# A two-layer hybrid decoder trunk with experts: last pairs split, an output product moved, a refill in halves, a second queue

## The edit

The last group of the last layer brings units 4 and 5 in a transfer each (`n < 4`), with idle products ahead of unit 5. The output product `out2(1, 1)` comes before the transposes of x; the gain is multiplied into the router's weights, and three of four transposed copies are made by ScalarE, one by VectorE. The first refill of the ring (unit 0 of group 1) comes in halves, the first when the first half of unit 0's products is done; for this w1 and w3 units are laid out with the chunk outermost. From q = 2 on, except q = 4, ScalarE's queue brings the pairs that begin with units 2 and 8.

```diff
     if (l, q) == (DEPTH - 1, NQ - 1):
-        return n < SLOTS
+        return n < 4
...
+def by_scalar(l, q, n):
+    return n in (2, 8) and q >= 2 and q != X_AFTER + 1 and paired(l, q, n)
...
-LAST_IDLE = {4: (512, 512), 6: (512, 512, 512), 7: (512, 512, 512), "hid": (512,), "HIDT": (512,),
+LAST_IDLE = {4: (512, 512), 5: (512, 512), 6: (512, 512, 512), 7: (512, 512, 512), "hid": (512,), "HIDT": (512,),
...
+        def load_pair(eng, l, q, n):
+            i = RING_AT["moe", l, q, n]
+            both = ring[:, i % SLOTS:i % SLOTS + 2, :].rearrange("p u n -> p (u n)")
+            src = a["experts"][l, (q * MOE_UNITS + n) // 2].rearrange("p u n -> p (u n)")
+            eng.dma_start(both, src).then_inc(landed[i % SLOTS], 16)
...
+                if (q, n) == (1, 0):
+                    sp.wait_ge(first_half_used, at(first_half_used, l, 1))
+                    alone(sp)
+                    sp.dma_start(ring[:, i % SLOTS, 0:UNIT // 2], expert_unit(l, q, n)[:, 0:UNIT // 2]
+                                 ).then_inc(refill_in, 16)
+                    slot_free(i)
+                    sp.dma_start(ring[:, i % SLOTS, UNIT // 2:], expert_unit(l, q, n)[:, UNIT // 2:]
+                                 ).then_inc(landed[i % SLOTS], 16)
+                    return
+                if by_scalar(l, q, n):
+                    return
...
+                def load(k, group, unit):
+                    if s is first and group < NQ and by_scalar(l, group, unit):
...
+                        act.wait_ge(*used(s, n, k))
+                        alone(act)
+                        load_pair(act, l, group, unit)
+
+                load(4, q, 8)
                 act.wait_ge(*used(s, n, 4))
...
+                load(10, q + 1, 2)
                 last_part = len(column_parts(s, l, q)) - 1
...
-                for t in range(NT):
-                    act.wait_ge(X_ready, at(X_ready, l, NT + t + 1))
-                    square_x(2, t)
-                    rs_known(2, t)
+                act.wait_ge(X_ready, at(X_ready, l, NT + 1))
+                square_x(2, 0)
+                copy_x(0, 0)
+                copy_x(0, 1)
+                rs_known(2, 0)
+                act.wait_ge(X_ready, at(X_ready, l, NT + 2))
+                square_x(2, 1)
+                copy_x(1, 1)
+                rs_known(2, 1)
...
+                residual("out2", 0, 1)
                 dve.wait_ge(g3_in, 16)
-                residual("out2", 0, 1)
-                transposed_x("xT", g3[:, l, :], 0)
+                v.tensor_tensor(wr[:, :, :], wr[:, :, :], g3[:, l, :].unsqueeze(2).to_broadcast([P, KC, NG + NE]),
+                                ALU.mult).then_inc(wr_gained, 1)
                 residual("out2", 1, 1)
+                copy4(l, ("xT", 1, 0), HT[:, 1, 0:4, :])
...
                 take_logits(0)
-                transposed_x("xT", g3[:, l, :], 1)
                 choose_group(0)
...
+                    if (q, i) == (1, 0):
+                        pe.wait_ge(refill_in, at(refill_in, l, 16))
...
-                    u = landed_unit(i).rearrange("p (e c n) -> p e c n", e=QUAD, c=2)
+                    u = landed_unit(i).rearrange("p (c e n) -> p e c n", e=QUAD, c=2)
...
+                        if begins and (i, c) == (0, 0):
+                            last.then_inc(first_half_used, 1)
...
                 out2(0, 1)
+                out2(1, 1)
                 pe.wait_ge(X_ready, at(X_ready, l, NT + 1))
-                transpose_last_x(0)
-                out2(1, 1)
+                for i in range(2):
+                    transpose_x("xT", 0, i)
+                pe.wait_ge(*copied(l, ("out2", 0, 1)))
+                transpose_x("xT", 1, 0)
+                pe.wait_ge(wr_gained, at(wr_gained, l, 1))
                 logits(0)
                 pe.wait_ge(X_ready, at(X_ready, l, NT + 2))
-                transpose_last_x(1)
+                transpose_x("xT", 1, 1)
                 logits(1)
```

More of the change, by code:

```diff
@@ L85, in paired @@
     if (l, q) == (DEPTH - 1, NQ - 1):
-        return n < SLOTS
+        return n < 4
     return not (q == 1 and n == 0 or q == NQ - 1 and n == MOE_UNITS - 2)
+def by_scalar(l, q, n):
+    return n in (2, 8) and q >= 2 and q != X_AFTER + 1 and paired(l, q, n)
+X_AFTER = 3
 LANDING, _n = [], [0] * SLOTS
@@ L97 @@
     LANDING.append((_i % SLOTS, 16 * _n[_i % SLOTS]))
-X_AFTER = 3
 W2_ROWS = 2
@@ L174, in list_jobs @@
     jobs += two("hT2", 0) + [("q", 0, 0)] + two("hT2", 1) + [("q", 1, 0), ("q", 0, 1)] + [job for job in CROSS_PE if job != ("q rest",)]
-    jobs += [("out2", 1, 0), ("out2", 0, 1)] + two("xT", 0) + [("out2", 1, 1), ("router", 0)] + two("xT", 1) + [("router", 1)]
+    jobs += [("out2", 1, 0), ("out2", 0, 1), ("out2", 1, 1)] + two("xT", 0)
+    jobs += [("xT", 1, 0), ("router", 0), ("xT", 1, 1), ("router", 1)]
     return jobs + [("rank", 0), ("rank", 1), ("total",)]
@@ L475, in trunk @@
         H_ready = sem("H_ready", NT)
+        wr_gained = sem("wr_gained", 1)
+        first_half_used, refill_in = sem("first_half_used", 1), sem("refill_in", 16)
         slot_rs_full, slot_rs_ready = sem("slot_rs_full", 1), sem("slot_rs_ready", 2)
@@ L659, in ring_load @@
                     slot_free(i + 1)
-                    both = ring[:, i % SLOTS:i % SLOTS + 2, :].rearrange("p u n -> p (u n)")
-                    src = a["experts"][l, (q * MOE_UNITS + n) // 2].rearrange("p u n -> p (u n)")
-                    sp.dma_start(both, src).then_inc(landed[i % SLOTS], 16)
+                    load_pair(sp, l, q, n)
                     return
@@ L867, in quad @@
                     act.wait_ge(slot_rs_ready, at(slot_rs_ready, l, 1))
+                def load(k, group, unit):
+                    if s is first and group < NQ and by_scalar(l, group, unit):
+                        i = RING_AT["moe", l, group, unit]
+                        for j in (i, i + 1):
+                            _, _, freed_q, freed_n = RING[j - SLOTS]
+                            assert freed_q * MOE_UNITS + freed_n < q * MOE_UNITS + k
+                        act.wait_ge(*used(s, n, k))
+                        alone(act)
+                        load_pair(act, l, group, unit)
+                load(4, q, 8)
                 act.wait_ge(*used(s, n, 4))
@@ L1065, in _, with copy_x @@
                                  bk(l, job)[:, :].rearrange("p (c t s) -> p c t s", c=2, t=NT))
-                for t in range(NT):
-                    act.wait_ge(X_ready, at(X_ready, l, NT + t + 1))
-                    square_x(2, t)
-                    rs_known(2, t)
+                def copy_x(t, i):
+                    copy_out(l, ("xT", t, i), HT[:, t, 4 * i:4 * i + 4, :],
+                             bk(l, ("xT", t, i))[:, :].rearrange("p (c s) -> p c s", c=4))
+                act.wait_ge(X_ready, at(X_ready, l, NT + 1))
[7 more added lines that the diff above has]
+                rs_known(2, 1)
                 act.wait_ge(g_shift, at(g_shift, l, 1))
@@ L2163, in _ @@
                 out2(1, 0)
-                def transpose_last_x(t):
-                    for i in range(2):
-                        transposes(l, ("xT", t, i), [chunks_of_x(t)[:, 4 * i + j, :] for j in range(4)])
                 def logits(t):
@@ L2275, in expert_units @@
         w = g[name].reshape(DEPTH, NQ, QUAD, 4, 2, P, FF)
-        units[:, :, 4 * m:4 * m + 4] = w.transpose(0, 1, 3, 5, 2, 4, 6).reshape(DEPTH, NQ, 4, P, UNIT)
+        units[:, :, 4 * m:4 * m + 4] = w.transpose(0, 1, 3, 5, 4, 2, 6).reshape(DEPTH, NQ, 4, P, UNIT)
     w = g["exp_w2"].reshape(DEPTH, NQ, QUAD, P, 4, 2, D // 2)
```

## The computation

```python
DEPTH, SEQ, D_MODEL, N_GROUPS, EXPERTS_PER_GROUP, TOP_K, EXPERT_FF = 2, 256, 1024, 4, 8, 2, 512
for l in range(DEPTH):
    x = x + token_mixers(rmsnorm(x, norm1_g[l])) @ w_out[l]
    h = rmsnorm(x, norm2_g[l])
    x = x + memory_cross_attention(h, m, ...)          # its last step is o @ wo
    h = rmsnorm(x, norm3_g[l])
    x = x + hierarchical_moe(h, ...)

def hierarchical_moe(h, wg, bg, we, be, w1, w3, w2):
    g_logits = xt @ wg + bg                            # best of 4 groups per token
    e_in = (xt @ we + be) of the chosen group          # best 2 of its 8 experts
    gates = softmax(top_v) * g_gate
    ...
    return (silu(xb @ w1[e]) * (xb @ w3[e])) @ w2[e]   # for each expert e, times its gate, added per token
```

## The kernel as it stood

| | before |
|---|---|
| median of 3 | 1390.19 us (1389.9 to 1390.54) |
| profiled execution | 1391.37 us, its span 1389.3 us |
| TensorE busy | 1142.3 us (82%) |
| VectorE, ScalarE busy | 328.6 us, 193.1 us |
| queue 1 (SyncE's), bytes | 475.12 MB of 477.98 MB |
| chain that ended last | TensorE 55%, DMA 39% |
| transfers of a pair (4096 KB) | 77, 23.5 us from issue to landing |
| mean granted TensorE clock | 0.931 |

### Profiler output for the unedited kernel

The page is one execution under the profiler, slowest core; times in us unless marked ns, Lnnn a source line. Parts: engine busy times, 40 slices in busy tenths (PEclk is TensorE's granted clock), DMA queues, the critical chain, the costliest instruction groups (busy, mean ns, idle before and its releaser), DMA issues.

```text
span 1389.3 us, 14623 instructions
## 1 busy us (share of the span) xinstructions
PE 1142.3 (82%) x6078; PEld 557.2 (40%) x6078; DVE 328.6 (24%) x856; ACT 193.1 (14%) x461; POOL 46.0 (3%) x87
## 2 busy tenths in 40 slices
PE   9999999997868677676769999999975757667479
PEld 6775455553323232222315776465321212222123
DVE  2216553131211110110102286233210101101011
ACT  3024412110101000000002252230100000000000
POOL 1111001000000000000001100100000000000000
PEclk9999999999989899987989999999988878899889
DMA  9563274399999999999998354546999999999997
GB/s 384 228 242 121 79 292 171 128 390 424 427 434 436 432 427 437 432 429 436 433 426 355 121 182 174 221 181 272 436 429 431 436 430 431 434 434 429 434 428 299
DMA packets 25364, 477.98 MB, mean 344 GB/s; under 512 B 3062, under 2 KB 4046, under 8 KB 5454
## 3 DMA queue, kind: packets, MB, share of 16 engines
q1 hardware_dynamic: 24375, 475.12, 81.5%
q10 hardware_dynamic: 919, 1.87, 0.4%
HBM read 475.93 MB, written 1.05 MB: 343 GB/s over the span
## 4 chain that ended last, share of the span: by engine, by line
PE 55%; DMA 39%; DVE 4%; ACT 1%; issue 1%; POOL 0%; DVEq 0%; SPq 0%; ACTq 0%; POOLq 0%
PE bank L1640 52%; DMA ring<-experts 39%; PE bank L1647 2%; DMA con<-const 0%; DVE X L1219 0%; DVE proj_ht L1203 0%; DVE fox_ssd L1384 0%; DVE proj_ht L1117 0%; DVE Y L1475 0%; DVE Y L1470 0%; ACT proj_ht L885 0%; DVE keys_values L1122 0%; DVE dqt_sco L1474 0%; ACT proj_ht L856 0%; ACT fox_ssd L840 0%
## 5 line engine op out<-in xcount | busy, mean ns | idle before, releaser
L1640 PE MATMUL bank<-ring,proj_ht 128*32 128x512 f32 (+3 forms) x3392 | 563.8, 662 | 198.1 <-DMA ring<-experts 188.4
L1640 PEld LDWEIGHTS bank<-ring,proj_ht 128*32 128x32 f32 (+1 forms) x3392 | 193.9, 135 | 514.6 <-issue 304.8
L1640 PE MATMUL bank<-ring,H 128*128 128x512 f32 x256 | 112.5, 593 | 0.0
L1219 DVE TENSOR_TENSOR X<-X,bank 128x512 f32<-128x512 f32 (+1 forms) x66 | 44.3, 672 | 287.1 <-PE bank L1640 286.9
L1203 DVE SCALAR_TENSOR_TENSOR proj_ht<-Y,bank 128x512 f32<-128x512 f32 x14 | 14.9, 1068 | 237.6 <-PE bank L1640 237.6
L1640 PEld LDWEIGHTS bank<-ring,H 128*128 128x128 f32 x256 | 48.0, 190 | 55.8 <-issue 55.0
L1640 PE MATMUL bank<-fox_ssd,proj_ht 128*128 128x512 f32 (+3 forms) x180 | 63.3, 555 | 2.1 <-ACT proj_ht L885 1.4
L1640 PE MATMUL bank<-ahead,conv_mem 128*128 128x512 f32 x128 | 56.6, 595 | 1.8 <-DVE keys_values L1122 1.8
L1640 PE MATMUL bank<-ring,conv_mem 128*128 128x512 f32 x128 | 56.5, 594 | 0.0
L1640 PE MATMUL bank<-proj_ht,ring 128*128 128x256 f32 x256 | 56.1, 380 | 0.0
L1182 DVE TENSOR_TENSOR proj_ht<-bank,g 128x256 f32<-128x256 f32 x64 | 27.1, 425 | 116.5 <-PE bank L1640 116.5
(11 more groups left out here) (234 smaller groups left out, 832.3 us busy)
## 6 DMA issues: line engine op xcount, KB each, us to landing
ring<-experts SPq DMA_DIRECT2D x77, 4096.0 KB, 23.5
ring<-dense SPq DMA_DIRECT2D x24, 2048.0 KB, 8.3
ring<-experts SPq DMA_DIRECT2D x23, 2048.0 KB, 7.9
ahead<-dense SPq DMA_DIRECT2D x4, 2048.0 KB, 24.9
ring<-dense SPq DMA_DIRECT2D x6, 1024.0 KB, 19.1
ahead<-experts SPq DMA_DIRECT2D x3, 2048.0 KB, 12.6
conv_mem<-experts SPq DMA_DIRECT2D x3, 2048.0 KB, 17.4
fox_ssd<-experts SPq DMA_DIRECT2D x2, 2048.0 KB, 9.5
```

The lines of the kernel that those rows point to most:

```text
L1219: v.tensor_tensor(x, x, bank[b][:, 0:w], ALU.add).then_inc(s.x_added, 1)
L1640: return nc.tensor.matmul(dst, lhsT, rhs, start=start, stop=stop)
```

## Measured

The kernel now needs 1.2% more time.

The changed kernel took 1407.82 us (median of 4, 1406.41 to 1408.79) against 1390.37 us of the kernel before: ratio 1.0121, 95% interval 1.0107 to 1.0134 (worked out over all runs, so it need not be the quotient of the medians). I had forecast 1383 us, between 1377 and 1387.5 us.

What follows compares the result with a forecast made beforehand. Weight transfers were taken to bound the kernel where the change acts, DMA engines always busy at 433 GB/s. 1390.2 - 3.0 (stream's start) - 4.2 (end) = 1383 us, second queue counted as nothing; range 1377 to 1387.5 us.

Steps and rivals of the forecast that it cites:

- the term put at nothing: Second queue, ScalarE's: moves the same bytes through DMA engines already full, so counted as nothing, with 3 us either way.
- The way to a slower kernel that the prediction named: Expert stages: two queues sharing engines lower the rate 1.5% over some 700 us, 10.5 us more, 1393.5 us; slower: chance 0.05.
- The start of the stream: Each layer's expert weight stream: halved first refill about 0.95 us earlier, router copies moved 0.5 us; 3 us in all.
- The thin place that the prediction pointed to: Just behind the first refill, issued at 966.31 after unit 0, the stream thins out; refilling in halves makes it 0.95 us earlier.
- The end: Last group: unit 4 lands 4.8 us earlier, only unit 5 left at 1349.68, at full pace; 4.4 us less, 4.2 counted.

## Review

### Why the prediction was wrong

**The main cause.** The kernel became 17.5 us slower because of the second queue, ScalarE's, which brought 19 of 77 pairs of units beside SyncE's. Taken out of the change, it gave back 19.7 us (1407.8 to 1388.1 us); added alone to the kernel before, it cost 19.7 us (1390.6 to 1410.3 us). The prediction counted nothing for it, "with 3 us either way", because it moves the same bytes through engines that are already full. That was the step that failed: the term put at nothing measured 19.7 us. The rate was indeed not lower while transfers ran: during the 20.26 us in which TensorE waited for one pair at 397 us, they moved 437 GB/s. What changed is the order of landing. On one queue pairs landed one after the other, about 9.7 us apart (29.05 us for three), in the order in which TensorE needs them. With both queues at work the pair needed first landed together with the next one (in that wait SyncE's queue moved 4.55 MB and ScalarE's 4.19 MB, and the pair issued at 389.26 landed at 417.43, the one issued at 393.93 at 417.29), so the wait for it was 20.26 us in place of 10.61 us; and as the ring of three pairs is refilled only when units have been used, the stream then ran out: 4 GB/s at 436 to 440 us, 25 GB/s at 504 to 508 us. Over both expert stages it lost 19.2 us where the kernel before lost 0.9 us.

The Trainium skill, in the section "Queues, rings and completion order" of "DMA: Bandwidth & Descriptors", says that each DMA engine goes round the queues that it has work for, a packet at a time. By that rule a transfer on a second queue gets a share of every engine in place of standing behind the others, and the trace agrees: the two queues moved 4.55 and 4.19 MB side by side in the wait for one pair.

**The way to a slower kernel that the prediction named** was two queues sharing the engines, 10.5 us more, to 1393.5 us. The place was right, the mechanism not: I had a lower rate of the busy engines, and it was engines with nothing to do. A lower rate would grow with the number of transfers; with ScalarE bringing one pair of a group the kernel took 1411.4 us with units 8 and 9 and 1398.8 us with units 2 and 3. What goes the way of the times is how often a transfer of ScalarE's queue landed ahead of the pair issued before it: in the profiled executions 8 times of 9 with units 8 and 9, 2 of 10 with units 2 and 3, 3 of 19 with both (1407.8 us), so not in proportion. And with all pairs on ScalarE's queue (1429.4 us) the rate was 431 GB/s wherever that queue worked alone, and a pair took 31 to 34 us in place of 25 us to land at each change from one queue to the other. I gave a slower kernel 1 chance in 20, from a share of busy time; whether the stream could run dry is not in that share.

**The start of the stream, 1.5 us a layer.** The prediction let the experts' stream start 1.5 us earlier in each layer, 3 us in all: 0.5 us by taking copies out of the router and 0.95 us by the first refill in halves. These parts came out about as forecast where the clock stayed up: in layer 1 the span from SyncE's issue at the end of `out2(0, 1)` to unit 0 of the experts fell from 18.91 to 18.2 us (18.20 in the whole change, 18.21 without the second queue), and the first refill went out 1.19 us behind the start of unit 0 in place of 2.04 us. But the time did not follow: the whole change without the second queue took 1388.1 us, and with nothing changed but the split of the last group's pair the kernel took 1387.7 us. So the 3 us counted for this term measured nothing that shows: by the two ratios, 0.9977 (0.9966 to 0.9988) and 0.9980 (0.9970 to 0.9990), I estimate 0.4 us with 2.1 us either way. The trace of the change without the second queue shows three places where it went. In layer 0 TensorE's clock fell to half in the router, and unit 0 began 1.2 us later than before in place of earlier. In layer 1 the stream came only 0.3 us earlier: the first pair that TensorE waited for landed at 1027.88 against 1028.14 us. The kernel's own loads for group 0 keep the engines busy until the refill, so its start is set by them too, and the last of these was issued at 958.08 us against 958.10 us before; it landed at 968.46 us, so the refill issued at 965.24 us stood behind it. The thin place that the prediction pointed to is there in both kernels and no smaller. Windows of 1 us in the kernel before:

```profile
966.00:967.00 1.00, 1.00 (x16) 0.39 (x12) 0.00 (x0) 0.00 (x0) 0.00 (x0) 1.00 0.77 328
...
968.00:969.00 1.00, 1.00 (x10) 1.00 (x11) 0.00 (x0) 0.00 (x0) 0.00 (x0) 1.00 0.73 295
```

and in the change without the second queue:

```profile
966.00:967.00 1.00, 1.00 (x12) 0.26 (x8) 0.00 (x0) 0.00 (x0) 0.00 (x0) 1.00 1.06 311
967.00:968.00 1.00, 1.00 (x11) 0.38 (x4) 0.00 (x0) 0.00 (x0) 0.00 (x0) 1.00 0.62 180
```

The last number is the GB/s. Against 432 GB/s the kernel before lost 1.0 us from 966 to 969 us (246 GB/s in its second microsecond), and this one 1.1 us from 965 to 968 us (344 GB/s in its first). So filling that place would have given about 1 us, by this estimate, and not 1.5 us. In the fifth group of layer 1 the same kernel lost 1.9 us more: TensorE stood idle there for 4.02 and 3.67 us with no wait that the profile shows (3.01 and 1.37 us before), and the stream thinned (366 GB/s from 1168 to 1176 us, 430 before). These are places in one execution each; how much of them comes again in every one was not tried.

**The end, 4.2 us.** The prediction let the last group's units 4 and 5 come in a transfer each, so that only unit 5 is left to work on when the last byte of the two has landed. Mechanism and nearly the size were right: alone, splitting the last group's pair of units 4 and 5 made the kernel 3.2 us faster (1390.9 to 1387.7 us), and in the whole change without the second queue the last group ran 4.0 us shorter from the landing of unit 5 on (from 1350.90 to the start of the last unit's second half at 1380.83, 29.9 us, against 1349.68 to 1383.57, 33.9 us). Alone, unit 6 began 4.3 us earlier than before (1354.40 against 1358.70 us) and the last unit's second half 3.7 us earlier (1379.84 against 1383.57 us): in between 0.6 us of the lead was lost again, 0.15 us of it in a wait for a transfer that the profile shows. With the second queue at work, the rest of the change, this split among it, was still worth 2.5 us (1410.3 us with the queue alone, 1407.8 us with all), from four runs each, of which the lowest with the queue alone (1408.2 us) lies under the highest with all (1408.8 us).

**The sum.** Without the queue the change is worth 2.5 us, not 7.2 us: about 3 us from the end, and from the start nothing that the times show. With the queue's 19.7 us that is the 17 us and more by which the kernel became slower.

### What to carry to other kernels

A queue that is kept full is also an order: here its transfers landed one by one in the order of use, and in a ring that is refilled on use this kept the stream alive. With the DMA engines full already, a second queue brought no rate and changed that order; before adding one, ask which transfer it would overtake, and what the consumer does between getting the late one and freeing the next slot. And when a wait gets longer, compare the bytes moved during the wait with the bytes waited for: twice as many at full rate speaks for overtaking, not slowness, and the landings of the two transfers settle it.

### What the runs showed of the hardware that was not expected

TensorE's granted clock fell to half in a stretch in which the profile shows the engine busy all the time. In the router of layer 0, in the change without the second queue, the windows are:

```profile
276.00:284.00 8.00, 8.00 (x51) 5.93 (x49) 2.35 (x8) 2.71 (x5) 0.75 (x2) 1.00 0.84 324
...
284.00:288.00 4.00, 4.00 (x16) 3.55 (x17) 3.07 (x17) 0.00 (x0) 0.00 (x0) 0.53 0.95 403
288.00:292.00 4.00, 4.00 (x19) 3.55 (x18) 0.99 (x7) 0.00 (x0) 0.00 (x0) 0.61 1.06 453
```

The clock is the third number from the end. The share 0.53 is nearly all at 1.2 GHz, the lower of the two levels (the other is 2.4 GHz). Before it fell the engine had done the output products, then transposes and the logits, small products with no wait between them that the busy time shows. The drop came in the profiled executions of three of the five kernels with the new order of the router (the one above, and those with one pair of a group on ScalarE's queue), and in none of three with the old order. It was not in the profile of the whole change, nor in that of the kernel with all pairs on ScalarE's queue. Matmul ends are modelled, so 8.00 of 8.00 us need not be full work in the array. The Trainium skill, in "HAM oscillation — how this bites in real kernels" of "TensorE: Matmul & The Clock Gate", has the clock fall over a wait for data, once in every tile of its example. No such wait shows here, and the clock fell all the same. What brought it was not tried.
